# HGRN gates by tanh instead of sigmoid, and half of each level's decayed factors

## What was changed

The three sigmoids become sigmoid(z) = (1 + tanh(z/2)) / 2. The halves are carried along: the gate's affine step uses half of 1 - lb and the middle of lb and 1; `hq` and `gg` become twice their value by an added 1 in the product, and this factor of 4 is taken out by `scale=0.5` in the square ahead of the norm and by a quarter of the output gain. From level 2 on, `produce` multiplies only the first blocks of the key side and the second blocks of the query side, in place of all 512 elements; the rest of `kq` stays zero from one memset.

```diff
-                    act.activation(bands(xn[:, tile], HH)[:, :, 0:2 * P], ab[:, :, 0:2 * P], ACT.Sigmoid)
-                    link(act.activation(gg(tile), ab[:, :, 3 * P:4 * P], ACT.Sigmoid))
+                    act.activation(bands(xn[:, tile], HH)[:, :, 0:2 * P], ab[:, :, 0:2 * P], ACT.Tanh, scale=0.5)
+                    link(act.activation(gg(tile), ab[:, :, 3 * P:4 * P], ACT.Tanh, scale=0.5))
...
-                        last = act.activation(pre[:, j * P:(j + 1) * P], sig_f(tile)[:, j], ACT.Identity,
-                                              scale=one_lb[:, g * 2 + j:g * 2 + j + 1], bias=lb[:, g * 2 + j:g * 2 + j + 1])
+                        last = act.activation(pre[:, j * P:(j + 1) * P], tanh_f(tile)[:, j], ACT.Identity,
+                                              scale=half_lb[:, g * 2 + j:g * 2 + j + 1], bias=mid_lb[:, g * 2 + j:g * 2 + j + 1])
...
-                        last = act.activation(h_on(tile)[:, j], cbank[:, 256 + j * P:256 + (j + 1) * P], ACT.Square,
+                        last = act.activation(h_on(tile)[:, j], cbank[:, 256 + j * P:256 + (j + 1) * P], ACT.Square, scale=0.5,
...
-                    copy(h_oT(tile), bands(cbank[:, 0:2 * P], HH), scale=ogain[:]).then_inc(h_oT_ready, 1)
+                    copy(h_oT(tile), bands(cbank[:, 0:2 * P], HH), scale=ogain4[:]).then_inc(h_oT_ready, 1)
...
+            def needed(of, b):
+                return bass.AP(tensor=of.tensor, offset=of.offset, ap=[list(of.ap[0]), [2 * P + b, 2], [2 * b, P // b], [1, b]])
+
             def produce(level):
                 to = kq[:, level % 2]
                 if level == 1:
                     dve.tensor_tensor(to[:, 2 * P:4 * P], hq, pre, ALU.mult).then_inc(h_factors, 1)
                 else:
-                    dve.tensor_tensor(to, hkq, sufpre, ALU.mult).then_inc(h_factors, 1)
+                    b = 1 << (level - 1)
+                    dve.tensor_tensor(needed(to, b), needed(hkq, b), needed(sufpre, b), ALU.mult).then_inc(h_factors, 1)
...
-                    dve.tensor_tensor(bands(hq, HH), ab[:, :, 0:P], sig_q(tile), ALU.mult).then_inc(h_factors, 1)
+                    dve.scalar_tensor_tensor(bands(hq, HH), tanh_q(tile), 1.0, ab[:, :, 0:P], ALU.add, ALU.mult).then_inc(h_factors, 1)
...
-                    dve.tensor_tensor(gg(tile), ab[:, :, 3 * P:4 * P], gg(tile), ALU.mult).then_inc(h_gs, 1)
+                    dve.scalar_tensor_tensor(gg(tile), gg(tile), 1.0, ab[:, :, 3 * P:4 * P], ALU.add, ALU.mult).then_inc(h_gs, 1)
...
-                    dve.tensor_scalar(one_lb[:], lb[:], -1.0, 1.0, ALU.mult, ALU.add).then_inc(lb_ready, 1)
+                    dve.tensor_scalar(half_lb[:], lb[:], -0.5, 0.5, ALU.mult, ALU.add)
+                    dve.tensor_scalar(ogain4[:], ogain[:], 0.25, None, ALU.mult)
+                    dve.tensor_scalar(mid_lb[:], lb[:], 0.5, 0.5, ALU.mult, ALU.add).then_inc(lb_ready, 1)
...
                     if p == 0:
+                        dve.memset(kq, 0.0)
                         link(dve.memset(scT, 0.0))
```

More of the change, by code:

```diff
@@ L187, in trunk @@
         lb = sb("lb", [P, 8])
-        one_lb = sb("one_lb", [P, 8])
+        half_lb = sb("half_lb", [P, 8])
+        mid_lb = sb("mid_lb", [P, 8])
         ogain = sb("ogain", [P, 1])
+        ogain4 = sb("ogain4", [P, 1])
         ss = sb("ss", [P, 1])
@@ L289, in in_fours, with tanh_q, tanh_f @@
             return bands(xn[:, tile], HH)[:, :, k * P:(k + 1) * P]
-        def sig_q(tile):
+        def tanh_q(tile):
             return in_fours(tile, 0)
-        def sig_f(tile):
+        def tanh_f(tile):
             return in_fours(tile, 1)
```

## The program it belongs to

```python
def hgrn2(xn, w_in, lower_bound, out_gain, w_out):
    q, f, i, g = jnp.split(xn @ w_in, 4, axis=-1)
    q = jax.nn.silu(q)
    gate = lower_bound + (1.0 - lower_bound) * jax.nn.sigmoid(f)
    k = 1.0 - gate
    bs = jnp.cumsum(to_chunks(jnp.log(gate)), axis=-2)
    ...
    scores = jnp.einsum('bhtd,bhsd,bhtsd->bhts', qc, kc, decay)   # decay = exp(bc[t] - bc[s]), causal
    ...
    o = rmsnorm(o, out_gain) * jax.nn.silu(g)
    return o @ w_out

def peer_ffn(xn, w_q, sub_keys, u_tab, v_tab):
    ...
    act = jax.nn.gelu(jnp.einsum('pd,phkd->phk', xb, u_tab[expert]), approximate=False)
    return jnp.einsum('phk,phkd->pd', gates * act, v_tab[expert])
```

## The kernel as it stood

| | before |
|---|---|
| time, median of 3 runs (lowest to highest) | 1494.77 us (1492.91 to 1495.61) |
| profiled execution: time, span | 1494.7 us, 1492.9 us |
| PE busy (share of the span) | 1298.6 us (87%) |
| DVE (VectorE) busy | 1130.5 us (76%) |
| ACT (ScalarE) busy | 636.4 us (43%) |
| POOL (GpSimd) busy | 600.9 us (40%) |
| DMA | 603.44 MB, mean 404 GB/s over the span |
| chain that ended last | PE 33%, DMA 29%, DVE 25%, ACT 7%, issue 4%, POOL 1% |

### One profiled run, no edit

How to read it: one execution, slowest core, us unless ns; L and a number is a source line. 1 busy time by engine, 2 the same in 40 slices (tenths; PEclk the granted TensorE clock), 3 DMA queues, 4 the chain that set the end, 5 groups by cost and what they waited for, 6 DMA issues and landing times.

```text
span 1492.9 us, 15516 instructions
## 1 busy us (share of the span) xinstructions
PE 1298.6 (87%) x4760; PEld 715.7 (48%) x4760; DVE 1130.5 (76%) x2625; ACT 636.4 (43%) x1850; POOL 600.9 (40%) x521
## 2 busy tenths in 40 slices
PE   9998988888887899998798789999889788978777
PEld 5654534333545566664354456656445343422222
DVE  3569797965798788788689778888868987675444
ACT  3334443443453344444455335344444543443334
POOL 0034445443354333343534343333454553434342
PEclk9999999999999899999999999999999999999999
DMA  9599899999999999999999999999999999999997
GB/s 379 202 371 416 353 409 421 421 420 423 422 421 421 411 396 421 401 420 422 421 421 421 422 397 383 421 421 421 421 382 421 422 421 421 421 422 421 422 421 297
DMA packets 83394, 603.44 MB, mean 404 GB/s; under 512 B 9904, under 2 KB 10608, under 8 KB 12016
## 3 DMA queue, kind: packets, MB, share of 16 engines
q0 software_dynamic: 74016, 536.90, 87.3%
q1 hardware_dynamic: 8576, 65.04, 10.5%
q10 hardware_dynamic: 720, 0.52, 0.1%
HBM read 601.38 MB, written 1.05 MB: 404 GB/s over the span
## 4 chain that ended last, share of the span: by engine, by line
PE 33%; DMA 29%; DVE 25%; ACT 7%; issue 4%; POOL 1%; DVEq 0%; POOLq 0%
DMA ring<-experts,idx 28%; PE acc L1487 18%; DVE ring L1080 11%; PE rbank L1437 3%; DVE h L1091 2%; PE ab L1359 2%; PE ab L1362 1%; ACT diag L556 1%; PE acc L1216 1%; ACT L667 1%; PE y L1227 1%; ACT coef L556 1%; DVE si L947 1%; DVE si L950 1%; DVE sv L949 1%
## 5 line engine op out<-in xcount | busy, mean ns | idle before, releaser
L1487 PE MATMUL acc<-ring,diag 128*128 128x512 f32 x1804 | 894.5, 622 | 177.8 <-ACT diag L556 170.8
L536 POOL DMA_INDIRECT ring<-experts,idx x510 | 594.6, 1166 | 814.6 <-PE acc L1487 689.5
L1080 DVE CUSTOM_DVE_ANT_0 ring<-ring,xn 128x1024 f32<-128x1024 f32 x512 | 625.2, 1223 | 208.1 <-DMA ring<-experts,idx 200.9
L1487 PEld LDWEIGHTS acc<-ring,diag 128*128 128x128 f32 x1804 | 321.2, 194 | 561.7 <-ACT diag L556 312.0
L667 ACT ACTIVATE gel<-dots 128x1 f32<-128x1 f32 x512 | 103.6, 202 | 726.3 <-DVE dots L1080 725.7
L556 ACT ACTIVATE diag<-ident,coef 128x128 f32<-128x128 f32 x451 | 181.2, 402 | 14.7
L556 ACT ACTIVATE coef<-gate,gel 128x1 f32<-128x1 f32 x512 | 151.0, 295 | 16.6
L1437 PEld LDWEIGHTS rbank<-xTs,wroute 128*128 128x128 f32 x832 | 115.0, 197 | 61.4 <-issue 61.1
L1437 PE MATMUL rbank<-xTs,wroute 128*128 128x128 f32 x832 | 115.8, 280 | 3.0 <-issue 3.0
L1091 DVE SCALAR_TENSOR_TENSOR h<-ring,coef,h 128x1024 f32<-128x1024 f32 x61 | 78.2, 1282 | 1.2 <-ACT coef L556 1.2
L1359 PEld LDWEIGHTS ab<-xTs,wmix 128*128 128x128 f32 x384 | 50.8, 195 | 11.7 <-issue 11.1
(11 more groups left out here) (269 smaller groups left out, 1075.9 us busy)
## 6 DMA issues: line engine op xcount, KB each, us to landing
wmix<-hgrn_in SPq DMA_DIRECT2D x21, 1024.0 KB, 9.5
wroute<-route_w SPq DMA_DIRECT2D x8, 2304.0 KB, 15.1
ring<-experts,idx POOLq DMA_INDIRECT x510, 14.4
wmix<-hgrn_out SPq DMA_DIRECT2D x7, 1024.0 KB, 9.4
ring<-attn_in SPq DMA_DIRECT2D x3, 1536.0 KB, 7.4
wmix<-attn_out SPq DMA_DIRECT2D x4, 1024.0 KB, 10.6
wroute<-hgrn_in SPq DMA_DIRECT2D x4, 1024.0 KB, 13.3
ring<-attn_in SPq DMA_DIRECT2D x2, 768.0 KB, 7.8
```

The lines of the kernel that those rows point to most:

```text
L536: pool.indirect_dma_start(out=ring[:, k * 2 * D:(k + 1) * 2 * D], out_offset=None, in_=experts, in_offset=bass.IndirectOffsetOnAxis(ap=idx ...
L1080: dve.tensor_tensor_reduce(out=u_rows(k), in0=u_rows(k), in1=xn[:, tile], scale=1.0, scalar=0.0, op0=ALU.mult, op1=ALU.add, accum_out=dots ...
L1487: last = nc.tensor.matmul(acc[:, j * HALF:(j + 1) * HALF], diag[:, m % DIAGS], v_rows(k)[:, j * HALF:(j + 1) * HALF], start=n % PER == 0, ...
```

## Forecast, written ahead of the run

Beside the expert rows, DMA at 421 GB/s was the limit most of the time, with TensorE or VectorE setting the pace in a few stretches. About 1 us twice plus 2.5 us made 4.5 us: 1490.3 us, range 1485.0 to 1494.5.

## Timing with the edit

The kernel needs nearly the same time, 0.27% less.

The changed kernel takes 1490.01 us (median of 11 runs, 1488.62 to 1492.72), the kernel before 1494.28 us (11 runs, 1492.91 to 1496.92). The ratio is 0.9973, with a 95% interval of 0.9965 to 0.9981: 4 us faster, clear of the scatter.

A forecast was written before the change was run, and what follows sets the result against it.

The forecast's parts named there:

- the full DMA hides most of the work saved: Beside the expert rows, the full DMA queue keeps the pace, hiding most of 20.5 us of ScalarE and 13 us of VectorE.
- The first term of its sum: TensorE starts earlier after the second table load: about 1 us, once in each of the two TensorE-bound stretches.
- The step that failed: Around 497.59 us TensorE could start up to 2.57 us earlier, but the next row's DMA arrival at 499.45 limits that to about 1.
- The second term: Around 1060 us, six lighter VectorE level rows give 1.6 us, plus part of two loads: 2.5 us of 3.5 lost.
- lighter factors win nothing where TensorE is full: In the two TensorE-bound stretches, the lighter VectorE wins nothing.
- The rival: Earlier pieces' weight loads collide anew with expert rows, a 374 GB/s-like stretch at half its loss: 1497.5 us; slower by over 0.2%: 0.05.

## Review

### Why the prediction was right in its sum and wrong in its parts

It said 1490.3 us in 1485.0 to 1494.5, faster with a chance of 0.58; measured were 1490.01 us and a ratio of 0.9973. The main cause of the gain is the table loads: tanh sits in Gelu's set, so ScalarE no longer changes sets around the gates, 16 loads of 1.283 us. With tanh alone the kernel took 1490.83 us (0.9978 of before), and with the same tanh and the loads forced back 1494.95 us (1.0008). Half the factors alone took 1492.96 us (0.9992, with 1 inside the interval).

- That the full DMA hides most of the work saved was right. 33 us of busy time went on two engines (ScalarE 636.4 to 614.7, VectorE 1130.5 to 1119.7), and 4 us came out.
- The first term of its sum, about 1 us at the start of each of two stretches in which TensorE never idles (the first HGRN piece of phases 1 and 2), was mis-sized. In phase 2 that stretch (from row 15 of the phase to row 40) became 3.9 us shorter, 82.17 to 78.30 us; in phase 1 it became 1.3 us shorter, 80.83 to 79.51. The step that failed: in phase 1, a row that came off the DMA only at 499.45 us was taken to hold TensorE up after the sigmoids. But TensorE adds a row well behind its dot product. The row that it did next, at 502.63 us, was the one whose dot product had started at 497.27, with its data long there. So the start brought forward by the two loads was kept: in phase 2 TensorE went from the row ahead of the gates (the sigmoids, now tanh) to the row behind them in 2.93 us in place of 5.79. The TensorE clock added to it: from there to the next row it took 5.03 us at a granted clock of 0.66 of full speed on the mean, and 4.00 at 0.84. Of the 3.9 us some 2.9 are thus the wait behind the loads and 1.0 the clock; in phase 1 the two steps gave 2.2 and 0.7 us, of which 1.3 us were left at row 40. The clock around the sigmoids is not the same in every execution: with sigmoid and its loads kept in the first pieces, and tanh in the others, that stretch of phase 2 came out 2.1 us shorter as well, with the second step at a granted 1.00 in 3.38 us.
- What the prediction did not have is that a lead is given back. After the first piece of phase 2, rows 57 to 81 ran at 421 GB/s in both kernels and took 72.94 us before and 74.60 after: 1.7 of the 3.9 us went there, with the DMA full. It recurs: the three kernels with tanh in the first pieces took 74.4 to 74.7 us there, the four others 71.9 to 72.9, in one execution each. In phase 1, rows 40 to 100 took 1.0 us longer, and most of the first piece's 1.3 us went there.
- The second term, 2.5 us at the last piece of phase 2 from the lighter VectorE and part of the loads, was too large. The stretch (rows 81 to 100) became 1.4 us shorter, 50.33 to 48.96 us; it took 48.56 with half the factors alone and 49.54 with tanh alone. Its DMA did fill up, from 391 to 421 GB/s. In its last part, rows 92 to 100, half the factors alone filled it (422 GB/s), while with tanh alone it moved less than before (303 GB/s in place of 336). But the gain did not last: the first 16 rows of phase 3 took 41.58 us in place of 40.26, as they did with half the factors alone (41.66).
- That lighter factors win nothing where TensorE is full is borne out as far as one execution can: alone they made that stretch of phase 2 0.7 us shorter, 82.17 to 81.51.
- The rival, new collisions of the weight loads that make the kernel slower, did not come. Something milder did: in rows 52 to 60 of phase 1 the DMA moved 364 GB/s in place of 387, in a stretch of unchanged length (24.6 us).

So the sum was right partly by luck: a term too small by 3 us in phase 2 was offset by one too large and by what the full DMA took back. The share of the parts was wrong too: it gave the factors 1.6 us and the loads 2.9, where tanh alone gives 0.22% (3.3 us) and the factors on top of it 0.05%, which the intervals don't clear.

The Trainium skill, "ScalarE: Activation LUTs", section "What ACT_TABLE_LOAD costs", gives a load 1283 ns, and the trace agrees with 1283 on every group. The same section adds about 1380 ns of drain to every change of set; here the kernel before has the diagonal end at 491.75, the load from 491.76 to 493.04 and the sigmoid at 493.06 us, so a change of set cost little more than its load, 1.31 us from end to start. The measurement decides.

### What to carry to other kernels

A function moved into the set that its neighbours use takes out two loads, not one, and the place to count them is where another engine waits behind them and then has no idle time for long: there a start brought forward was kept until the DMA was full again. It is not the only place, though: tanh in the first of the four pieces of each phase gave a ratio of 0.9989, in the other three 0.9988. Before saying that late data will eat such a gain, look up which row that engine is working on; it may be a row behind the one that waits. And where a full DMA rules the stretches between, expect part of the lead to come back as waiting for bytes. A full mean rate is no proof that rows come sooner: a row waits for the last of its 16 parts.

### What was not expected of the hardware

- A VectorE product of 256 elements in blocks (of 2 to 64) takes 425 ns, the same as one over adjoining elements, and 512 take 692 ns: only the number of elements counted.
- Filling the DMA in the middle of the kernel does not have to bring the end forward. With half the factors alone, 3.5 us in which the DMA ran below 421 GB/s vanished at the last HGRN piece of phase 2, 2.0 us more of it stood at the end of the span as idle DMA, and the time fell by about 1.2 us, which the scatter doesn't clear.
- The 16 parts of one gather of 1 MB can land far apart while the mean rate is full: in the kernel after, the last 32 gathers had their last part 7.4 us behind the middle one, in the kernel before 3.7 us, and VectorE began the rows that it waited for 0.02 to 0.03 us behind that last part.
